# Conv projections of the 64 sample tokens moved between blocks of 512, the last output chunk handled in column pieces, gate passes spread over attention tiles, and weight loads cut in four

**Profile.** The page is one execution under the profiler, slowest core; times in us unless marked ns, Lnnn a source line. Parts: engine busy times, 40 slices in busy tenths (PEclk is TensorE's granted clock), DMA queues, the critical chain, the costliest instruction groups (busy, mean ns, idle before and its releaser), DMA issues.

```text
span 3458.3 us, 54793 instructions; the slowest of 8 cores (3434.4 to 3458.3 us)
## 1 busy us (share of the span) xinstructions
PE 3329.8 (96%) x18998; PEld 1643.9 (48%) x18998; DVE 1198.0 (35%) x1989; ACT 915.5 (26%) x1571; POOL 860.8 (25%) x1045
## 2 busy tenths in 40 slices
PE   7899999999998999999999999999999999999997
PEld 4555555555544444444444444455544444444443
DVE  0476666667676222222211111111112232111465
ACT  1355555455554111111111111111113331111111
POOL 2233333333334222222200000222221113322233
PEclk9999999999999999999999999999999999999999
DMA  9634333433331313131224443866662115665643
GB/s 166 122 74 81 73 81 70 81 70 71 73 66 33 49 25 49 25 49 25 46 58 104 109 92 81 167 152 141 154 144 48 25 25 126 137 144 140 206 151 118
DMA packets 151702, 315.80 MB, mean 91 GB/s; under 512 B 32112, under 2 KB 57328, under 8 KB 146940
## 3 DMA queue, kind: packets, MB, share of 16 engines
q0 software_dynamic: 39232, 134.54, 24.5%
q1 hardware_dynamic: 112200, 177.76, 17.0%
HBM read 351.46 MB, written 95.32 MB: 129 GB/s over the span
## 4 chain that ended last, share of the span: by engine, by line
PE 88%; DMA 4%; issue 2%; DVE 2%; ACT 2%; POOL 1%; POOLq 0%; ACTq 0%; DVEq 0%; SPq 0%
PE bank L146 88%; DMA m_scr<-mt 1%; DMA xT<-xTp 1%; DMA fv_p<-v 1%; ACT ge L163 1%; DVE st L181 1%; DVE acc L173 1%; POOL aC L173 0%; ACT pt L163 0%; POOL pt L169 0%; DMA wcb<-wcM 0%; ACT k L168 0%; ACT rl L163 0%; POOL mt L173 0%; POOL pt L705 0%
## 5 line engine op out<-in xcount | busy, mean ns | idle before, releaser
L146 PE MATMUL bank<-xT,wcb 128*128 128x512 bf16 (+1 forms) x3840 | 728.2, 343 | 7.1 <-DMA wcb<-wcM 6.5
L146 PE MATMUL bank<-xT,cwb 128*128 128x512 bf16 (+1 forms) x3840 | 702.5, 343 | 8.9 <-DVE us L173 8.1
L146 PE MATMUL bank<-xT,wkqg 128*128 128x512 bf16 (+1 forms) x2880 | 608.3, 348 | 8.7 <-DMA wkqg<-wkqg 5.0
L146 PEld LDWEIGHTS bank<-xT,wcb 128*128 128x128 bf16 x3840 | 327.1, 98 | 370.3 <-issue 13.5
L146 PEld LDWEIGHTS bank<-xT,cwb 128*128 128x128 bf16 x3840 | 325.1, 98 | 373.4 <-issue 16.4
L173 DVE TENSOR_TENSOR mt<-bank,gt 128x512 f32<-128x512 f32 (+1 forms) x240 | 143.5, 598 | 1032.5 <-PE bank L146 883.5
L163 ACT ACTIVATE pt<-st,ncc 128x512 bf16<-128x512 f32 (+4 forms) x492 | 314.8, 647 | 427.0 <-DVE st L181 352.0
L163 ACT ACTIVATE gt<-bank,bm 128x512 f32<-128x512 f32 (+1 forms) x240 | 147.0, 612 | 969.0 <-PE bank L146 965.0
L146 PEld LDWEIGHTS bank<-xT,wkqg 128*128 128x128 bf16 x2880 | 245.4, 99 | 274.1 <-issue 35.2
L181 DVE SCALAR_TENSOR_TENSOR st<-bank,cq 128x512 f32<-128x512 f32 x480 | 291.3, 608 | 201.0 <-PE bank L146 172.9
L173 DVE TENSOR_TENSOR acc<-acc,pt 128x512 f32<-128x512 f32 (+3 forms) x396 | 260.7, 658 | 0.9 <-POOL pt L705 0.4
(11 more groups left out here) (137 smaller groups left out, 2543.8 us busy)
## 6 DMA issues: line engine op xcount, KB each, us to landing
m_scr<-mt SPq DMA_DIRECT2D x128, 256.0 KB, 2.2
pv<-m_scr SPq DMA_DIRECT2D x128, 256.0 KB, 5.5
cwb<-wc POOLq DMA_DIRECT2D x12, 2048.0 KB, 16.8
wkqg<-wkqg POOLq DMA_DIRECT2D x11, 1536.0 KB, 15.1
mw<-wm POOLq DMA_DIRECT2D x16, 1024.0 KB, 13.9
x<-xp SPq DMA_DIRECT2D x16, 1024.0 KB, 7.2
y_p<-rr SPq DMA_DIRECT2D x16, 1024.0 KB, 4.8
wcb<-wcC POOLq DMA_DIRECT2D x16, 896.0 KB, 10.8
```

The lines of the kernel that those rows point to most:

```text
L146: return lambda e: e.matmul(out, lhsT=lhsT, rhs=rhs, start=start, stop=stop)
```

**Old kernel.**

| | before |
|---|---|
| time, median of 3 runs | 3450.51 us (3449.12 to 3451.85) |
| the profiled execution | 3459.89 us, span of its slowest core 3458.3 us |
| TensorE (PE) busy | 3329.8 us, 96% of the span |
| DVE, ScalarE (ACT), GpSimd (POOL) busy | 1198.0, 915.5, 860.8 us |
| mean granted TensorE clock of that core | 0.984 |
| granted clock, 300 to 400, 600 to 700, 1400 to 1600 us | 0.98, 0.94, 1.00 |
| attention heads | about 130 to 1115 us |
| conv chunks 1 to 11 | about 1115 to 1757 us |

**Computes.**

```python
q, k, v, logf, g_fox, b_gate, u, g_conv, mq, g_mem = _project(x, w_in, fox_bf)   # u = c_gate * h_in
o_fox = attention(q, k, v, decay=cumsum(logf))      # 12 heads x 128, causal; the 64 sample tokens read 1024 cached ones too
c = conv3(u) + conv_b                               # depthwise, 1536 channels
o_mem = softmax(mq @ mk) @ mv                       # 4 heads x 256, 256 memory tokens
y_fox  = (o_fox * silu(g_fox)) @ w_fox_out
y_conv = (b_gate * c * silu(g_conv)) @ w_conv_out
y_mem  = (o_mem * silu(g_mem)) @ w_mem_out
g1, g2, g3 = split(sigmoid(x @ w_merge + b_merge))
y = layernorm(2**0.25 * x + (g1*y_fox + g2*y_conv + g3*y_mem) @ w_o) * ln_g + ln_b
# k, v, logf, the last two u, mk and mv are outputs as well
```

**Patch.** In the conv chunks the four 64-token projections run one behind each of the four blocks of 512 tokens, with buffers of their own. In the attention heads the gate's last passes are put off to the next two tiles, the copy of the row sums moves from GpSimd to DVE, the fill is put in another order with the value projections spread through it, and weights are loaded in four pieces some tiles apart (those of the values one head later). In the prologue one query projection moves ahead of a group of transposes. The last output chunk is normalised and stored in four pieces of 512 columns. A constant that nothing reads is dropped, and the rows of the first value weight are padded from 268 to 288 columns.

```diff
     def silu_exp(bk, tn, dst, rdst):   # Exp and COPY at the eviction stay
-        S.add(ACT, ACTF(ge..., AF.Ln, bias=1.0), ...)
-        S.add(ACT, ACTF(ge..., AF.Exp, scale=-1.0), ...)
-        S.add(POOL, TT(dst, gr..., ge..., ALU.mult), ...)
+        def log1p(): ...   # Ln
+        def gate(): ...    # Exp, then the POOL multiply
+        if now[0] is None:
+            log1p()
+            gate()
+        else:
+            later.append((now[0] + 1, log1p))
+            later.append((now[0] + 2, gate))
...
-    run_all(k_group(0, 3))
+    run_all(k_group(0, 3) + q_group(0, 3))
...
     def issue_PV(i):
         h, tb, kc, first, last = tiles[i]
+        now[0] = i
...
             if last:
-                S.add(POOL, COPY(pt[hi][:], A[:]), reads=[rA], writes=[r_pt[hi]])
+                S.add(DVE, COPY(pt[hi][:], A[:]), reads=[rA], writes=[r_pt[hi]])
...
-                later.append((i + 2, s1))
+                later.append((i + 1, s1))
                 later.append((i + 3, s2))
...
     def conv_pieces(c, tabled):
...
-        for tb, (t0, tn) in enumerate(TBLK):
+        late = []
+        for tb in (4, 0, 1, 2, 3):
+            t0, tn = TBLK[tb]
...
-            out += group(cmm(1, tb), tn, ev_c)
-            out += group(cmm(2, tb), tn, ev_h)
-            out += group(cmm(0, tb), tn, ev_b)
-            out += group(cmm(3, tb), tn, ev_g)
+            gs = [group(cmm(1, tb), tn, ev_c), group(cmm(2, tb), tn, ev_h), group(cmm(0, tb), tn, ev_b), group(cmm(3, tb), tn, ev_g)]
+            if tb == 4:
+                late = gs
+            else:
+                out += gs[0] + gs[1] + gs[2] + gs[3] + late[tb]
...
     for h in range(H):
...
-            fill += q_group(n, 0, past_block[0]) + vs
-            for tb in (1, 2, 4, 3):
+            fill += q_group(n, 0, past_block[0])
+            rest = []
+            for tb in (1, 2, 3, 4):
                 if h > 0 or tb > 2:
-                    fill += k_group(n, tb)
+                    rest.append(k_group(n, tb))
                 if tb == 1:
-                    fill += g_group(n, 0, past_block[0])
-                if tb < 3:
-                    fill += q_group(n, tb, past_block[tb]) + g_group(n, tb, past_block[tb])
-            for tb in (4, 3):
-                fill += q_group(n, tb, past_block[3]) + g_group(n, tb, past_block[3])
+                    rest += [g_group(n, 0, past_block[0]), q_group(n, 1, past_block[1]), g_group(n, 1, past_block[1])]
+            nv = (len(vs) // 4 + len(rest) - 1) // len(rest)
+            for grp in rest:
+                fill += vs[:4 * nv] + grp
+                vs = vs[4 * nv:]
+            fill += q_group(n, 4) + g_group(n, 4)
+            for tb in (2, 3):
+                fill += q_group(n, tb, past_block[tb]) + g_group(n, tb, past_block[tb])
...
-        def pre(h=h):
-            if h + 2 < H:
-                load_kw(h + 2)
-            if h % 2 == 0 and h // 2 + 2 < 6:
-                load_vw(h // 2 + 2)
+        hooks = {2: [lambda: load_cache(0)]} if h == 0 else {}
+        for q in range(4):
             if h + 2 < H:
+                hooks.setdefault(12 + 6 * q, []).append(lambda q=q: load_kw(h + 2, q, q + 1))
+            if h % 2 == 1 and h // 2 + 2 < 6:
+                hooks.setdefault(9 + 6 * q, []).append(lambda q=q: load_vw(h // 2 + 2, q, q + 1))
...
     for tc, (t0, tn) in enumerate(TCH):   # output projection and layernorm
...
+        if tc == 16:
+            def center(db): ...       # DVE: (r - mean) * ln_g, 512 columns
+            def scale(eng, db): ...   # DVE: r * rstd + ln_b, or ACT: r * rstd and POOL: + ln_b; then the store of the 512 columns
+            S.add(ACT, ACTF(rstd..., AF.Sqrt, ...), ...)
+            center(0)
+            S.add(DVE, lambda e: e.reciprocal(...), ...)
+            scale(POOL, 0)
+            center(1)
+            scale(POOL, 1)
+            center(2)
+            scale(DVE, 2)
+            center(3)
+            scale(DVE, 3)
+            break
```

More of the change, by code:

```diff
@@ L218 @@
     ("identb", [128, 128], BF16), ("identf", [128, 128], F32), ("onesb", [128, 128], BF16),
-    ("masknegb", [128, 128], BF16),
 ]
@@ L312, in build @@
     onesb = B("onesb", [128, 128], BF16, [r_const])
-    masknegb = B("masknegb", [128, 128], BF16, [r_const])
     identf = B("identf", [128, 128], F32, [r_const])
@@ L344, in build @@
     S.add(DVE, lambda e: e.memset(ftm[:], 0.0), writes=[r_ftm])
-    for t, n in ((identb, "identb"), (identf, "identf"), (onesb, "onesb"), (masknegb, "masknegb")):
+    for t, n in ((identb, "identb"), (identf, "identf"), (onesb, "onesb")):
         S.add(SP, DMA(t[:], I[n]), writes=[r_const], dmasem=dconst)
@@ L358, in build @@
     r_vw = [[Res(f"vw{i}_{g}") for g in range(4)] for i in range(2)]
-    wvf = [bw("wv0", [128, 16 * 268], BF16, r_vw[0]), bw("wv1", [128, 16 * 256], BF16, r_vw[1])]
+    wvf = [bw("wv0", [128, 16 * 288], BF16, r_vw[0]), bw("wv1", [128, 16 * 256], BF16, r_vw[1])]
     def wvt(g):
         if g == 0:
-            return wvf[0][:].rearrange("p (c n) -> p c n", n=268)
+            return wvf[0][:].rearrange("p (c n) -> p c n", n=288)[:, :, 0:268]
         return wvf[g % 2][:, 0:16 * 256].rearrange("p (c n) -> p c n", n=256)
@@ L445, in load_vw @@
         else:
-            cast(wvt(g), I["wv"][g - 1], r_vw[s], sem or d_vw[s])
+            cast(wvt(g)[:, g0 * 4:g1 * 4, :], I["wv"][g - 1][:, g0 * 4:g1 * 4, :], r_vw[s][g0:g1], sem or d_vw[s])
     for g in range(4):
@@ L484, in build @@
     k32i, v32i, gei = [0], [0], [0]
+    now = [None]
+    later = []
     d_fl = S.dmasem("fl")
@@ L553, in silu_exp, with log1p, gate @@
         S.add(ACT, COPY(gr[s][:, 0:tn], banks[bk][:, 0:tn]), reads=[bankr[bk]], writes=[r_gr[s]])
-        S.add(ACT, ACTF(ge[s][:, 0:tn], ge[s][:, 0:tn], AF.Ln, bias=1.0), reads=[r_ge[s]], writes=[r_ge[s]])
-        S.add(ACT, ACTF(ge[s][:, 0:tn], ge[s][:, 0:tn], AF.Exp, scale=-1.0), reads=[r_ge[s]], writes=[r_ge[s]])
-        S.add(POOL, TT(dst, gr[s][:, 0:tn], ge[s][:, 0:tn], ALU.mult), reads=[r_ge[s], r_gr[s]], writes=[rdst])
+        def log1p():
+            S.add(ACT, ACTF(ge[s][:, 0:tn], ge[s][:, 0:tn], AF.Ln, bias=1.0), reads=[r_ge[s]], writes=[r_ge[s]])
+        def gate():
+            S.add(ACT, ACTF(ge[s][:, 0:tn], ge[s][:, 0:tn], AF.Exp, scale=-1.0), reads=[r_ge[s]], writes=[r_ge[s]])
+            S.add(POOL, TT(dst, gr[s][:, 0:tn], ge[s][:, 0:tn], ALU.mult), reads=[r_ge[s], r_gr[s]], writes=[rdst])
+        if now[0] is None:
[4 more added lines that the diff above has]
+            later.append((now[0] + 2, gate))
     def g_group(h, tb, need=-1):
@@ L611, in build @@
     S.add(DVE, SCAN(cumS[:], lcT[:], PAST + NS), reads=[r_lc, r_one], writes=[r_cums])
-    run_all(q_group(0, 3) + g_group(0, 3) + k_group(0, 4) + q_group(0, 4) + g_group(0, 4))
+    run_all(g_group(0, 3) + k_group(0, 4) + q_group(0, 4) + g_group(0, 4))
     r_cscr = Res("cum_scr")
@@ L685, in build @@
     cnt = {"o": 0, "s": 0, "st": 0, "pt": 0, "ao": 0}
-    later = []
     def take(what, n):
@@ L835, in build, with main_pieces @@
     ntile = len(tiles)
-    def main_pieces(h):
+    def main_pieces(h, hooks):
         out = []
@@ L847, in main_pieces @@
             out.append((colsof(i) + PAD, lambda i=i: issue_PV(i), i))
+            out += [(0, fn, -1) for fn in hooks.get(i - first_of[h], ())]
         return out
@@ L854, in build, with load_cw @@
     cwb = [None, None]
-    def load_cw(c):
-        cast(cwb[c % 2][:], I["wc"][c], [r_cw[c % 2]], d_cw[c % 2])
+    def load_cw(c, g0=0, g1=4):
+        cast(cwb[c % 2][:, g0 * 4:g1 * 4, :], I["wc"][c][:, g0 * 4:g1 * 4, :], [r_cw[c % 2]], d_cw[c % 2])
     r_aC = [[Res(f"aC{c}_{tb}") for tb in range(5)] for c in range(12)]
@@ L866, in build @@
     r_u0 = Res("u0")
+    r_cgs, r_bgs, r_scs, r_tbs = Res("cgs"), Res("bgs"), Res("scs"), Res("tbs")
     r_us = Res("us")
@@ L878, in conv_buffers @@
         conv["sx"] = b("sx", [128, 512], F32, [r_sx])
+        for n, rr in (("cgs", r_cgs), ("bgs", r_bgs), ("scs", r_scs), ("tbs", r_tbs)):
+            conv[n] = b(n, [128, NS], F32, [rr])
         up = conv["up"]
@@ L894, in cmm, with ev_c, ev_h @@
             return mm
-        for tb, (t0, tn) in enumerate(TBLK):
-            st = {}
-            def ev_c(bk, tb=tb, tn=tn, st=st):
-                st["k"] = ci[0] % 2
-                ci[0] += 1
[L901 to L905, removed]
+        late = []
+        for tb in (4, 0, 1, 2, 3):
+            t0, tn = TBLK[tb]
+            if tb < 4:
+                k = ci[0] % 2
+                ci[0] += 1
+                cg, bg, sc, tbf = (conv[n][k] for n in ("cg", "bg", "sc", "tb"))
+                rcg, rbg, rsc, rtb = r_cg[k], r_bg[k], r_sc[k], r_tb[k]
+            else:
+                cg, bg, sc, tbf = (conv[n] for n in ("cgs", "bgs", "scs", "tbs"))
+                rcg, rbg, rsc, rtb = r_cgs, r_bgs, r_scs, r_tbs
+            def ev_c(bk, tn=tn, cg=cg, rcg=rcg):
```

(135 more changed lines are left out.)

**After the run.** Run time went down by 1.6%.

The changed kernel takes 3396.83 us; the ratio to the kernel before is 0.9839, 95% interval 0.982 to 0.9859. Several of its runs were disturbed on one or both dies (up to 7625 us), so the time given is that of an undisturbed run; two more undisturbed ones took 3394.03 and 3395.69 us. The profiled execution has a span of 3395.1 us.

What follows compares the result with a forecast made beforehand. TensorE, busy 96% of the span, was taken to bound the kernel, its idle time and lost clock being winnable. Gains of 35 + 8 + 8 + 5 + 2 = 58 us, taken as 55, gave 3395 us, range 3375 to 3425 us.

Steps and rivals of the forecast that it cites:

- Waits in the heads: Attention heads: two thirds of TensorE's 52 us of waits there would go, 35 us.
- the four waits that make up the 52 us: Attention heads: TensorE's waits for scaled scores 19.6, reciprocal of row sums 14.5, row-sum copy 9.2, mask on GpSimd 8.8 us.
- The step that failed: Attention heads: gate passes would no longer stand four deep before the reciprocal and the exp; part of the 35 us.
- Clock given back: Attention heads: idling also costs TensorE clock, some 3 us beside one wait; over twelve heads 8 us back.
- Value projections behind one another's stores under the weight loads: Attention heads: value projections would stop queueing behind stores while two big weight loads fill the DMA engines; within the 35 us.
- Conv chunks: Conv chunks: ten waits for the sample tokens' chain, 8.1 us together, go as a block of 512 hides it: 8 us.
- The end: After the last eviction: in pieces, seven DVE passes of about 0.7 us set the end; last store about 5 us earlier.
- Prologue: Prologue: the query projection ahead of the transposes hides about 2 us.
- The rival: Attention heads: reordered fill and more DVE work delay the next head's first tiles, 5 us each, 60 in all: 3462 us.

**Why the prediction was right.**

Forecast were 3395 us, a gain of 55 us, and 3396.83 us were measured. The main cause lies in the attention heads, 38 of the 54 us in the median core, and is two parts of the change, shown by putting parts back:

- **The row-sum copy on DVE** (with the subtraction one tile earlier): 29 us. With nothing of the change left in the heads the kernel took 3440 us, and DVE waited 28 us for the copy in the mean core (the mean of the eight); with this part alone it took 3411 us, and that wait was gone. TensorE's waits in the heads fell with it from 57 to 44 us in the mean core, and the time that its clock fell short of full clock from 22 to 11 us.
- **The weight loads in pieces, the value weights a head later**: 23 us more; with copy and loads, and old gates and order, 3388 us. DVE's waits for the stores of the values fell from 22.8 to 2.4 us in the mean core, TensorE's waits from 44 to 29 us, the shortfall of its clock from 11 to 5.5 us.
- **The order of the fill** (value projections spread through it) cost 8 us: 3388 us with the old order put back, 3397 us with the new. It also seems to cure what the loads cure, since with the new order and the old loads the kernel took 3395 us and DVE waited for no value store; the gates were put off in that kernel as well, and the two were not separated. So only one of the two cures was needed, and the loads are the cheaper one.
- **The gate passes put off**: nothing to be seen, with the new order (3396 against 3397 us) or the old (3388 both).

The 29 and the 23 us are steps in this order. Taken out of the finished change one at a time, the copy is worth 17 us and the loads nothing; the loads without the copy were not run.

The copy is read best at a head's end. Before (timeline: start, us, engine, operation, idle before and who ended it):

```profile
622.77 1.27 POOL L173 TENSOR_TENSOR sg<-gr,ge 128x512 f32<-128x512 f32 x1 [2.89 <-ACT pt L163]
624.00 0.28 POOL L705 TENSOR_SCALAR_AFFINE_SELECT pt<-pt 128x128 bf16<-128x128 bf16 x1
624.24 0.60 POOL L169 CAST pt<-acc 128x512 bf16<-128x512 f32 x1
...
624.95 0.69 DVE L173 TENSOR_TENSOR pt<-acc,pt 128x512 bf16<-128x512 f32 x1 [1.83 <-POOL pt L169]
...
625.10 0.38 PE L146 MATMUL bank<-pt,onesb 128*128 128x512 bf16 x1 [0.81 <-POOL pt L705]
...
625.79 0.38 PE L146 MATMUL bank<-pt,onesb 128*128 128x512 bf16 x1 [0.32 <-DVE pt L173]
```

and after:

```profile
518.97 0.28 DVE L173 TENSOR_TENSOR acc<-acc,pt 128x128 f32<-128x128 f32 x1
519.35 0.43 DVE L169 CAST pt<-acc 128x512 bf16<-128x512 f32 x1
...
519.90 0.68 DVE L173 TENSOR_TENSOR pt<-acc,pt 128x512 bf16<-128x512 f32 x1
...
522.66 0.59 PE L146 MATMUL bank<-pt,onesb 128*128 128x512 bf16 x2
```

Before, the copy stood behind a gate multiply and a mask on GpSimd, which works in program order; DVE, which also makes the scaled scores, waited 1.83 us for it, and TensorE waited in turn, at a point where the fill had run out. After, copy and subtraction follow the last addition on DVE itself, and the row-sum matmuls start without a wait. With the copy put back on GpSimd in the finished change (3414 us) it is another matter: the gates were put off there, DVE waited only 1.9 us for the copy in the mean core, and instead the subtraction, a tile later, ran beside a gate multiply (1.69 us at one head's end, against 0.68 in the row above).

Term by term:

- *Waits in the heads, two thirds of 52 us, 35 us.* Right in place, too large in size: the four waits that make up the 52 us fell to 26 us over the whole span, by half. TensorE's waits in the heads, with the rows that grew, fell from 57 to 36 us on the slowest core and from 54 to 33 in the mean core, by 21. The step that failed was that gates stood in front of the reciprocal of the row sums; that wait is 14.5 us before and 14.4 after. What stands right in front of it on ScalarE at the head's end above is the eviction of a key projection, before and after alike (ScalarE's timeline, before, then after); moving that eviction was not tried:

```profile
627.54 0.58 ACT L168 ACTIVATE k<-bank 128x512 f32<-128x512 f32 x1
628.02 0.59 ACT L163 ACTIVATE rl<-bank 128x512 f32<-128x512 f32 x1
```

```profile
524.63 0.58 ACT L168 ACTIVATE k<-bank 128x512 f32<-128x512 f32 x1
525.11 0.59 ACT L163 ACTIVATE rl<-bank 128x512 f32<-128x512 f32 x1
```

  A cost that the forecast does not have is the new wait of 4.2 us in the last head, where the sample tokens' conv chain now runs.

- *Clock given back, 8 us.* Too small. In the mean core the shortfall against full clock fell from 23 to 8.5 us, by 14. On the slowest core it fell by 20, from 29, but 7 us of the 29 are stretches at a granted clock of 0.81 that the kernel with nothing kept in the heads does not have either, so they are not what the change took away. The other 22 us are stretches at half clock of 3.4 or 6.8 us, and most of them follow a head's end. The two errors cancel in part: 43 us were forecast for the heads, 38 measured in the median core, 42 on the slowest.
- *Value projections behind one another's stores under the weight loads.* Right, as the 23 us of the loads show. Before the change DVE waited 11.5 us for these stores in the mean core; with the copy moved alone it waited 22.8 us.
- *Conv chunks, 8 us.* 12.6. The ten waits of 0.8 us went, and a chunk is 1.12 us shorter; the 0.34 us beyond the wait at that place (0.78 us) was on no row of waits, and its cause is open.
- *The end, 5 us.* 3.5. The trace has six DVE passes, not the seven of the forecast, and two of them ran at twice their length beside GpSimd's additions, which took 1.57 us each and not 1.1. At 0.74 us each, the two passes would have been done 0.76 + 1.00 = 1.8 us sooner, which is an estimate and makes up the difference.
- *Prologue, 2 us.* 1.3 in the median core, which is not shown to be more than chance: with the same prologue the seven kernels with parts put back took 128.2 to 130.9 us up to the first score matmul, the kernel before 130.6.
- *The rival, in which the new order moves blocks to the head's end and costs 60 us.* The sign was right, the size 8 us. (Its 3462 us do not follow from its terms: 3395 + 60 is 3455.) It does not show as waits: beside the kernel with the old order put back, on three cores, the time in which the fill's matmuls keep TensorE busy grew instead: value projections 171.7 against 168.1 us, 64-column ones 22.0 against 20.9, the others of 512 columns 1 to 4 us more. A single matmul of these takes as long in both (273 ns for the values, 193 ns for 64 columns), so they follow one another less closely; why was not tried.

That the sum came out within 2 us is in part luck: the heads gave 5 us less than the 43 forecast, and of what was counted on there the gates gave nothing and the order cost 8 us; the conv chunks gave 4.6 us more, the end 1.5 us less, and the 58 us had been rounded to 55.

**What to carry to other kernels.**

When an engine that feeds the bottleneck (here DVE) waits for a small step on a third engine, look at what stands in that engine's queue, and move the step to the engine that made its input: 0.4 us of extra work there at each of 48 row sums bought 29 us, together with an earlier subtraction. Count a short wait on a dense TensorE stream at more than its row, as the clock may fall behind it: here 54 us of waits stood beside 23 us of lost clock before and 33 beside 8.5 after, so 1.3 to 1.4 times the row, and 1.7 times for the waits that went. Parts that cure the same stall show nothing when put back singly, so put them back together before calling any of them idle, and then keep the cheapest.

**What the runs showed of the hardware.**

A DVE operation with two SBUF inputs took far longer beside a GpSimd operation that reads SBUF. The addition of 384 columns took 0.55 us before, at 625.56 us, and here, in the changed kernel, 1.62 us beside a gate multiply:

```profile
521.51 1.27 POOL L173 TENSOR_TENSOR sg<-gr,ge 128x512 f32<-128x512 f32 x1 [0.30 <-ACT ge L163]
521.58 1.62 DVE L173 TENSOR_TENSOR acc<-acc,pt 128x384 f32<-128x384 f32 x1
```

It began 0.07 us after the multiply and ended 0.42 us behind it, so most of its own length came after. The Trainium skill, SBUF — State Buffer, section "Who interferes with whom", says that a DVE instruction with two SBUF inputs contends with a GpSimd instruction that reads SBUF, because its second input comes through an interface that the two share. The rows agree, 1.62 against 0.55 us, and so do the two passes of 1.50 and 1.74 us at the end. Where DVE starts first it is GpSimd that is slow: before, a mask that began at 618.66 us, 0.04 us behind a DVE addition of 256 columns, took 0.53 us against 0.29 for the next one.
